# A macaron decoder layer on eight cores: the first pair of feed-forward chunks by sixteen plain block products

**Profile.** How to read it: one execution, slowest core, us unless ns; L and a number is a source line. 1 busy time by engine, 2 the same in 40 slices (tenths; PEclk the granted TensorE clock), 3 DMA queues, 4 the chain that set the end, 5 groups by cost and what they waited for, 6 DMA issues and landing times.

```text
span 1326.1 us, 14516 instructions; the slowest of 8 cores (1314.2 to 1326.4 us)
## 1 busy us (share of the span) xinstructions
PE 1241.5 (94%) x5781; PEld 1031.9 (78%) x5781; DVE 744.6 (56%) x810; ACT 524.5 (40%) x661; POOL 481.9 (36%) x347
## 2 busy tenths in 40 slices
PE   5689999999999999999996998989999998999985
PEld 4478888888888888888875887978878887767874
DVE  5553645445453645445458549961153347989777
ACT  3523232323233232323223244510146557857664
POOL 3663554536263554546234324401164432000001
PEclk9789999999999999999998998989999999999998
DMA  6421112112021111112021121105212327998994
GB/s 207 159 64 48 48 48 64 47 50 80 18 79 48 48 48 55 46 59 74 22 80 34 64 65 60 45 9 159 64 64 96 96 84 238 299 330 297 345 313 144
DMA packets 29910, 139.11 MB, mean 105 GB/s; under 512 B 3846, under 2 KB 4230, under 8 KB 21140
## 3 DMA queue, kind: packets, MB, share of 16 engines
q1 hardware_dynamic: 28660, 133.39, 31.4%
q10 hardware_dynamic: 1184, 4.81, 1.1%
HBM read 137.61 MB, written 0.52 MB: 104 GB/s over the span
## 4 chain that ended last, share of the span: by engine, by line
PE 73%; DVE 15%; DMA 5%; ACT 3%; POOL 2%; issue 2%; ACTq 0%; DVEq 0%; SPq 0%
PE banks L830 10%; PE banks L360 10%; PE banks L831 10%; PE banks L832 10%; PE banks L362 10%; PE banks L361 10%; DMA own_weights<-in_w_own 4%; DVE x_transposed L331 3%; PE banks L1342 2%; PE banks L354 2%; DVE mixer L1168 2%; DVE segments L331 2%; PE banks L1395 1%; PE banks L1538 1%; POOL segments L506 1%
## 5 line engine op out<-in xcount | busy, mean ns | idle before, releaser
L506 POOL TENSOR_TENSOR segments<-sums,segments 128x512 fp32r<-128x512 f32 x88 | 132.8, 1516 | 127.9 <-ACT segments L499 127.9
L882 DVE SCALAR_TENSOR_TENSOR x_and_later<-banks,x_and_later 128x512 f32<-128x512 f32 x176 | 121.1, 689 | 98.8 <-PE banks L362 98.7
L830 PE MATMUL banks<-x_transposed,segments 128*128 128x512 f32 x352 | 139.6, 397 | 26.4 <-DVE x_transposed L580 14.2
L360 PE MATMUL banks<-mixer_parts 128*128 128x512 f32 x352 | 138.1, 392 | 11.0 <-DVE x_and_later L882 10.4
L214 POOL TENSOR_TENSOR segments<-raw,segments 128x1024 fp32r<-128x1024 f32 x32 | 79.5, 2498 | 171.0 <-ACT segments L209 171.0
L831 PE MATMUL banks<-x_transposed,segments 128*128 128x512 f32 x352 | 139.0, 395 | 0.0
L832 PE MATMUL banks<-x_transposed,segments 128*128 128x512 f32 x352 | 138.9, 395 | 0.0
L361 PE MATMUL banks<-mixer_parts 128*128 128x512 f32 x352 | 137.7, 391 | 0.0
L362 PE MATMUL banks<-mixer_parts 128*128 128x512 f32 x352 | 137.7, 391 | 0.0
L520 POOL TENSOR_TENSOR mixer_parts<-mixer,mixer_parts 128x1024 fp32r<-128x1024 f32 x22 | 52.6, 2392 | 169.8 <-ACT mixer_parts L516 169.8
L830 PE MATMUL banks<-mixer_parts,segments 128*128 128x512 f32 x264 | 104.1, 394 | 5.8 <-issue 4.2
(11 more groups left out here) (268 smaller groups left out, 2630.3 us busy)
## 6 DMA issues: line engine op xcount, KB each, us to landing
mixer<-in_w_own SPq DMA_DIRECT2D x34, 1024.0 KB, 12.6
raw<-in_w_ffn SPq DMA_DIRECT2D x42, 512.0 KB, 4.0
own_weights<-in_w_own SPq DMA_DIRECT2D x21, 1024.0 KB, 11.6
raw<-in_w_split SPq DMA_DIRECT2D x33, 512.0 KB, 4.0
mixer<-in_w_ffn SPq DMA_DIRECT2D x24, 512.0 KB, 5.6
raw<-in_w_own SPq DMA_DIRECT2D x11, 1024.0 KB, 12.0
x_and_later<-in_x_t SPq DMA_DIRECT2D x8, 512.0 KB, 12.3
x_and_later<-in_x_nat ACTq DMA_DIRECT2D x2, 2048.0 KB, 9.1
```

Of the source, the lines that this page charges most:

```text
L360: nc.tensor.matmul(ps, lh, rh, start=start, stop=False)
L506: nc.gpsimd.tensor_tensor(lo, src, hi, ALU.subtract).then_inc(sem("f_split"), 1)
L830: nc.tensor.matmul(bank, wh[:, c], BH[j][:, k, :], start=first, stop=False, skip_group_check=True)
L882: nc.vector.scalar_tensor_tensor(out=xs, in0=down_ps(o), scalar=0.5 / ALPHA, in1=xs, op0=ALU.mult, op1=ALU.add).then_inc(sem("f_down_evac" ...
```

**Timings so far.**

| | before |
|---|---|
| time, median of 3 (range) | 1328.83 us (1327.61 to 1329.3) |
| span of the profiled execution, slowest core | 1326.1 us |
| spans of the 8 cores | 1314.2 to 1326.4 us |
| PE busy | 1241.5 us (94%), 5781 matmuls |
| DVE busy | 744.6 us (56%) |
| ACT busy | 524.5 us (40%) |
| POOL busy | 481.9 us (36%) |
| HBM read | 137.61 MB, 104 GB/s over the span |
| chain that ended last | PE 73%, DVE 15%, DMA 5%, ACT 3%, POOL 2%, issue 2% |

**Reference program.**

```python
def swiglu(x, wg, wu, wd):
    return (jax.nn.silu(x @ wg) * (x @ wu)) @ wd
...
        x = layer_norm(DEEPNORM_ALPHA * x + 0.5 * swiglu(x, ffn_wg[i, 0], ffn_wu[i, 0], ffn_wd[i, 0]),
                       ln_g[i, 0], ln_b[i, 0])
        mix = token_mix(x, w_in[i], b_in[i], b_forget[i], conv_w[i], conv_b[i], mh_norm_g[i],
                        w_branch_a[i], w_branch_b[i], w_mix_out[i])
        x = layer_norm(DEEPNORM_ALPHA * x + mix, ln_g[i, 1], ln_b[i, 1])
        x = layer_norm(DEEPNORM_ALPHA * x + 0.5 * swiglu(x, ffn_wg[i, 1], ffn_wu[i, 1], ffn_wd[i, 1]),
                       ln_g[i, 2], ln_b[i, 2])
        gate = jax.nn.sigmoid(x @ w_ple_gate[i] + b_ple_gate[i])
        x = layer_norm(DEEPNORM_ALPHA * x + gate * (p[i] @ w_ple[i]), ln_g[i, 3], ln_b[i, 3])
```

**Change tried.** For the first pair the 14 products with sums become 16 plain block products: 8 with the first half of the tokens, then 8 with the second half, each pair a = 0, a = 1 accumulated in a PSUM bank. Silu and the product with the up branch then read PSUM directly, with no copies and combinations. The block (0, 1) of the tokens is split too, as X01, in the buffer of A22's parts; `t4_op` therefore waits until X01's four products are done. The token sums stay, as later sets use them, behind the splits of the plain blocks. The transposed tokens' first half is loaded by ScalarE's queue, beside the weights on SyncE's. The down projection and all later pairs keep their work; `copy`, `combine`, `silu` and `hidden` count from the second pair. Cut to its core:

```diff
-        N_SETS, N_PROD, N_SUMS = 2 * FI, 14 * FI, 8 * FI
+        N_SETS, N_PROD, N_SUMS = 2 * FI, 8 + 14 * (FI - 1), 8 * (FI - 1)
         A11, A12, S1, S2, A22, S3, S4 = range(7)
-        ORDER = [(s, j) for j in range(7) for s in range(2)]
+        FIRST = [(s, f, a) for a in range(2) for f in range(2) for s in range(2)]
+        ORDER = list(FIRST)
         for g in range(2, N_SETS, 2):
             ORDER += [(g, A11), (g, A12)] + [(g - 1, S4)] * (g > 2) + [(g, j) for j in (S1, S2, A22, S3)]
             ORDER += [(g + 1, A11), (g + 1, A12), (g, S4)] + [(g + 1, j) for j in (S1, S2, A22, S3)]
...
-        SUM_ORDER = [(0, S1), (0, S2), (1, S1), (1, S2), (0, S4), (1, S4), (0, S3), (1, S3), (2, S1), (2, S2), (2, S3)]
+        SUM_ORDER = [(2, S1), (2, S2), (2, S3)]
...
         QUADS = [(0, 0), (1, 0), (1, 1), (0, 1)]
+        QUADS_0 = [(0, 0), (1, 0), (0, 1), (1, 1)]
         QUAD_AT = (1, 3, 2, 4)
+        BANK_0 = [{(0, 0): 0, (1, 0): 1, (0, 1): 6, (1, 1): 7}, {(0, 0): 4, (1, 0): 5, (0, 1): 2, (1, 1): 3}]
...
+        X01 = 7
+        BH.append(BH[A22])
+        BL.append(BL[A22])
...
-        B_AT = {A11: (0, 0), A12: (1, 0), S4: (1, 1)}
+        B_AT = {A11: (0, 0), A12: (1, 0), X01: (0, 1), S4: (1, 1)}
...
-        B_ORDER = (A11, A12, S1, S2, S4, A22, S3)
+        B_ORDER = (A11, A12, X01, S4, S1, S2, A22, S3)
...
-        def load_xt(sp, a, t):
...
+        def load_xt(eng, a, t):
...
-            if s >= 2:
-                g = s - 1 if s > 2 else 0
+            if s == 2:
+                sp.wait_ge(sem("f_split"), FIRST.index((0, f, 1)) + 1)
+            elif s > 2:
+                g = s - 1
                 sp.wait_ge(sem("f_sum"), sums(g, S3))
                 if f == 0:
...
             load_raw(sp, 0, 0)
-            load_xt(sp, 0, 0)
             load_raw(sp, 1, 0)
-            load_xt(sp, 1, 0)
             load_raw(sp, 0, 1)
+            load_raw(sp, 1, 1)
             load_xt(sp, 0, 1)
-            load_raw(sp, 1, 1)
             load_xt(sp, 1, 1)
...
 
+        def first_hi(act, n):
+            s, f, a = FIRST[n]
+            act.wait_ge(*fraw_in(s, f))
+            nc.scalar.copy(first_part(n)[0], quads(s)[2 * f + a]).then_inc(sem("f_hi"), 1)
+
+        def first_lo(pool, n):
+            s, f, a = FIRST[n]
+            hi, lo = first_part(n)
+            pool.wait_ge(sem("f_hi"), n + 1)
+            nc.gpsimd.tensor_tensor(lo, quads(s)[2 * f + a], hi, ALU.subtract).then_inc(sem("f_split"), 1)
...
             else:
 
-                act.wait_ge(sem("f_sum"), sums(1, S3))
-                act.wait_ge(sem("f_split"), at(1, A22) + 1)
+                act.wait_ge(sem("f_split"), len(FIRST))
...
-            a_hi(act, 0, A11)
+            load_xt(act, 0, 0)
+            load_xt(act, 1, 0)
+            first_hi(act, 0)
             b_hi(act, A11, 0)
             b_hi(act, A11, 1)
-            a_hi(act, 1, A11)
-            a_hi(act, 0, A12)
+            first_hi(act, 1)
+            first_hi(act, 2)
+            first_hi(act, 3)
             b_hi(act, A12, 0)
+            first_hi(act, 4)
             b_hi(act, A12, 1)
-            a_hi(act, 1, A12)
-            copy(act, 0, 0)
-            a_hi(act, 0, S1)
+            first_hi(act, 5)
+            first_hi(act, 6)
+            first_hi(act, 7)
+            b_hi(act, X01, 0)
+            b_hi(act, X01, 1)
+            b_hi(act, S4, 0)
+            b_hi(act, S4, 1)
             for dst, src in ((b_col, b_cols), (bif_col, b_if), (cw_col, conv_w), (cb_col, conv_b), (hide_col, seen_c),
                              (bf_col[0:H_A, :], b_forget)):
                 act.dma_start(dst, src).then_inc(sem("small_in"), 16)
             b_hi(act, S1, 0)
             b_hi(act, S1, 1)
-            copy(act, 1, 0)
-            a_hi(act, 1, S1)
+            first_silu(act, 0)
+            first_silu(act, 1)
+            hidden_hi(act, 0, 0)
+            hidden_hi(act, 0, 1)
+
+            act.wait_ge(sem("t_op"), 6)
+            act.dma_start(X[:, 0:4, :], x_nat[:, 0:4, :]).then_inc(sem("x_or_p_in"), 16)
+            a_hi(act, 2, A11, A12)
+            d_hi(act, 0, 0)
             b_hi(act, S2, 0)
             b_hi(act, S2, 1)
-            a_hi(act, 0, S2)
-            a_hi(act, 1, S2)
-            b_hi(act, S4, 0)
-            b_hi(act, S4, 1)
+            a_hi(act, 2, S1)
             b_hi(act, A22, 0)
             b_hi(act, A22, 1)
-            a_hi(act, 0, A22)
-            a_hi(act, 1, A22)
-
-            act.wait_ge(sem("t_op"), 6)
-            act.dma_start(X[:, 0:4, :], x_nat[:, 0:4, :]).then_inc(sem("x_or_p_in"), 16)
-            copy(act, 0, 1)
-            copy(act, 1, 1)
-            b_hi(act, S3, 0)
-            b_hi(act, S3, 1)
-            a_hi(act, 0, S3)
-            a_hi(act, 1, S3)
 
             act.wait_ge(sem("t_op"), 8)
             act.wait_ge(sem("b_lo"), 2 * B_ORDER.index(S4) + 2)
             act.dma_start(X[:, 4:8, :], x_nat[:, 4:8, :]).then_inc(sem("x_in"), 16)
-            a_hi(act, 0, S4)
-            a_hi(act, 1, S4)
+            first_silu(act, 2)
+            d_hi(act, 0, 1)
+            hidden_hi(act, 0, 2)
+            first_silu(act, 3)
+            b_hi(act, S3, 0)
+            b_hi(act, S3, 1)
...
+            dve.wait_ge(sem("f_mm"), 4)
             nc.vector.tensor_tensor(BF[A22][:, TWO[q], :], XQ[1, 0][:, TWO[q], :], BF[S2][:, TWO[q], :], ALU.subtract)\
                 .then_inc(sem("t_op"), 1)
...
-            for j in (A11, A12):
+            for j in (A11, A12, X01, S4):
                 b_lo(dve, j, 0)
                 b_lo(dve, j, 1)
-            sum_1_2(dve, 0)
-            combine(dve, 0, 0)
             t1_op(dve, 0)
             t1_op(dve, 1)
-            sum_1_2(dve, 1)
-            b_lo(dve, S1, 0)
-            b_lo(dve, S1, 1)
-            combine(dve, 1, 0)
             t3_op(dve, 0)
             t3_op(dve, 1)
             t2_op(dve, 0)
             t2_op(dve, 1)
-            sum_4(dve, 0)
-            sum_4(dve, 1)
+            first_hidden(dve, 0)
+            first_hidden(dve, 1)
+            b_lo(dve, S1, 0)
+            b_lo(dve, S1, 1)
+            sum_1_2(dve, 2)
             t4_op(dve, 0)
             t4_op(dve, 1)
             b_lo(dve, S2, 0)
             b_lo(dve, S2, 1)
-            b_lo(dve, S4, 0)
-            b_lo(dve, S4, 1)
+            sum_3(dve, 2)
+            first_hidden(dve, 2)
+            first_hidden(dve, 3)
             b_lo(dve, A22, 0)
             b_lo(dve, A22, 1)
-            sum_3(dve, 0)
-            sum_3(dve, 1)
             b_lo(dve, S3, 0)
             b_lo(dve, S3, 1)
-            hidden(dve, 0, 0)
-            sum_1_2(dve, 2)
-            sum_3(dve, 2)
-            combine(dve, 0, 1)
-            combine(dve, 0, 2)
-            combine(dve, 1, 1)
-            combine(dve, 1, 2)
-            combine(dve, 0, 3)
-            hidden(dve, 0, 1)
-            hidden(dve, 0, 2)
...
+        def first_silu(act, q):
+            f, h = QUADS_0[q]
+            act.wait_ge(*first_done(0, f, h))
+            nc.scalar.activation(GATE[:, f, h, :], PS[BANK_0[h][0, f]], ACT.Silu).then_inc(sem("f_silu"), 1)
+
+        def first_hidden(dve, q):
+            f, h = QUADS_0[q]
+            dve.wait_ge(sem("f_silu"), q + 1)
+            dve.wait_ge(*first_done(1, f, h))
+            nc.vector.tensor_tensor(UP[:, f, h, :], PS[BANK_0[h][1, f]], GATE[:, f, h, :], ALU.mult)\
+                .then_inc(sem("f_prod"), 1)
...
-            a_lo(pool, 0, A11)
-            a_lo(pool, 1, A11)
-            a_lo(pool, 0, A12)
-            a_lo(pool, 1, A12)
+            for n in range(len(FIRST)):
+                first_lo(pool, n)
             beside()
-            for j in (S1, S2, A22, S3, S4):
-                a_lo(pool, 0, j)
-                a_lo(pool, 1, j)
+            hidden_lo(pool, 0, 0)
+            hidden_lo(pool, 0, 1)
+            a_lo(pool, 2, A11, A12)
             d_lo(pool, 0, 0)
-            a_lo(pool, 2, A11, A12)
-            hidden_lo(pool, 0, 0)
+            a_lo(pool, 2, S1)
             d_lo(pool, 0, 1)
-            a_lo(pool, 2, S1)
-            hidden_lo(pool, 0, 1)
             hidden_lo(pool, 0, 2)
             for i in range(1, FI):
...
-            silu(act, 0, 0)
-            hidden_hi(act, 0, 0)
-            d_hi(act, 0, 0)
-            copy(act, 0, 2)
-            a_hi(act, 2, A11, A12)
-            copy(act, 1, 2)
-            silu(act, 0, 1)
-            silu(act, 0, 2)
-            d_hi(act, 0, 1)
-            a_hi(act, 2, S1)
-            silu(act, 0, 3)
-            hidden_hi(act, 0, 1)
-            hidden_hi(act, 0, 2)
             for i in range(1, FI):
                 u, g = 2 * i + 1, 2 * i + 2
                 a_hi(act, 2 * i, S2, A22, S3)
...
-                    if i and j == A12:
-
-                        pe.wait_ge(sem(f"f_comb{w}"), 4 * i - 1)
-                        if w:
-                            pe.wait_ge(sem("f_down_evac"), 16 * i)
-                    if i and j == S1:
-
-                        pe.wait_ge(sem(f"f_comb{w}"), 4 * i)
```

(114 more changed lines are left out.)

**Forecast.** TensorE was taken as the bound: 216 x 0.224 = 48.4 us from 10.5 gives 58.9, plus 2 to 3 is about 61.5 instead of 83.4, 22 us earlier; 1328.8 - 22 = 1306.8, predicted 1307 us, range 1301 to 1315.

**After the run.** New time over old: 0.9871, so faster.

| | before | after |
|---|---|---|
| time, median (range) | 1328.61 us (1327.61 to 1329.3), 4 runs | 1311.35 us (1310.29 to 1312.43), 4 runs |
| ratio, 95% interval | | 0.9871 [0.9858, 0.9884] |
| span of the profiled execution, slowest core | 1326.4 us | 1310.5 us |
| first down projection begins | 83.4 us | 65.8 us |

The kernel is 17.3 us faster.

The account below looks back on a forecast made before the run.

Parts of the forecast that it names:

- The cost of two more products: On TensorE in the first pair: two more plain products cost 24 matmuls, 5.4 us.
- The gain reaching the end: Behind the first down projection: dense and TensorE-bound work, so the 22 us gained should reach the end, 1306.8 us.
- The fear that an in-order queue holds up the next pair's splits or the down weights: ScalarE's and VectorE's queues: a blocked head holds those splits until all products are done; about 1334 us, slower 0.03.
- The start term: TensorE's first products from 10.5 us: 2 to 3 us added for lower clock and small waits, down projection at 61.5.
- 31.8 us of listed idle time: TensorE before the first down projection: waits for token sums and splits 14.8, GpSimd's weight-sum splits 12.8, issue 4.2 us.
- 30 us lost in the stretch: TensorE, 10.5 to 83.4 us: 192 matmuls would need 43.0 us at dense pace but take 72.9.

**Why the prediction was right, and where a term was off.**

The change makes the first pair of feed-forward chunks by 16 plain block products instead of 14 products of Strassen's scheme in Winograd's form, ten of which need sums of weight or token blocks. The kernel went from 1328.61 to 1311.35 us, ratio 0.9871 [0.9858, 0.9884]. The prediction was 1307 us, range 1301 to 1315, faster with a chance of 0.95.

**The main cause: no product of the first pair waits for a sum any more, nor for a combination of results.** Before, 192 matmuls took 72.9 us from the first one to the first down projection, at 83.4 us, and after 216 take 55.6, to 65.8 us. Inside the stretch TensorE's idle time fell from 21.3 to 2.6 us: 12.8 us were behind a split of a weight sum on GpSimd, 4.3 behind splits of tokens and token sums, and 4.2 behind a combination of results on VectorE. With one wait for a token sum put back ahead of the ninth product, the time rose by 7.0 us, which shows that such a wait is paid in full. Two rivals fell. With the loads put back on one queue in their old order the gain stayed (ratio 0.9869). With the token sums moved ahead of the later splits on VectorE, but still read by no product of the pair, nothing changed (down projection at 65.6 us).

**What is open: how the gain splits over the waits.** The 12.8 us were the wait for one split that took 10.9 us, beside an unbroken row of VectorE's operations; the shortest of these splits took 1.27 us. In the profiled execution six cores had it and two had not, and on those two the down projection began at 76.7 and 78.4 us instead of 83.4. By this an estimated 5 to 7 us of the slowest core's 17.6 belong to the long split. No run kept the sums and removed only this split, the wait for a combination or the order of VectorE's queue, so what a smaller change would have brought is not known.

**The cost of two more products was right.** The prediction counted 24 more matmuls at 0.224 us, 5.4 us, against the gain. With four products made twice, 48 matmuls added 10.9 us to the stretch and 11.2 us to the time, 0.23 us each.

**The gain reaching the end was right.** The prediction said that what follows the down projection's start is bound by TensorE. The down projection begins 17.6 us earlier and the time is 17.3 us lower. Over eight kernels its start moved between 61.7 and 87.5 us, and the rest of the span stayed between 1242.6 and 1245.2 us. The fear that an in-order queue holds up the next pair's splits or the down weights did not come true: those splits ended 14 and 7 us before they were wanted.

**The start term was mis-sized, by about 4 us.** The prediction let products run from 10.5 us with 2 to 3 us for a low clock and small waits, and put the down projection at 61.5 us. The loss was 55.6 - 216 x 0.224 = 7.2 us. The second half of the first token block, on ScalarE's queue, came at 13.4 us, as it shared the DMA engines with four weight loads on SyncE's: a gap of 2.6 us inside the first product. Six matmuls before the gap and 12 behind it started 0.43 us apart or a little more, which makes 4.1 us; the other 0.5 us is a spacing of 0.227 instead of 0.224 us. That the load order made the gap is shown by the run with all loads on one queue in the order of need: the half came at 10.2 us, there was no gap, only six matmuls were slow, the down projection began at 61.7 us and the time was 1309.3 us. The loads of the change alone, put into the kernel before, made it slower: ratio 1.004 [1.0025, 1.0054].

**One number was misread on the way.** The prediction set 31.8 us of listed idle time beside 30 us lost in the stretch, as if one explained the other. But 10.5 us of them are the wait for the first data, which lies before the stretch. The idle time in it was 21.3 us. Most of the other 8.6 us is the low clock: 33 matmuls of the stretch started about 0.43 us apart, 33 x 0.2 = 6.6 us (mean granted clock 0.79 from 26 to 83.4 us). The sum did not depend on it, as it was made from the count of matmuls at full pace.

**What to carry to other kernels.**

Where the arithmetic saved (two products, 5.4 us) is less than the waits that come with it (21.3 us idle, and 8.6 us of mostly low clock), do the start of a pipeline the plain way and make the sums beside it. But first look at every core and at what each wait is behind: here the longest was one split of 10.9 us that two cores did not have. Price an idle gap on TensorE with its slow restart: here 4.8 us of waiting cost 7.5. Order the first loads by the order in which the engine reads them: here a second queue brought no rate, and with it the second piece that was wanted came 3.2 us later.

**What the runs showed of the hardware that was not expected.**

The granted clock reads 1.00 in every trace while the first matmuls run, although they start 0.43 us apart, the spacing of the 1.2 GHz level. Behind a gap both readings occur at this spacing: 1.00 in the changed kernel (15.7 to 20.8 us), 0.50 in the run with the token sums ahead (18 to 20 us) and in the run with one wait put back (44.4 to 49.4 us). At the start the spacing has to be read, not the column; why they differ was not found out. The Trainium skill, page "TensorE: Matmul & The Clock Gate", section "What's actually happening", says that "the default state is throttled, and activity releases the throttle"; the first matmuls of these traces agree in their spacing. In the run with loads by need only six matmuls of the slowest core, from 11.3 us, were slow before the pace rose to 0.23 us, and up to 13 on the others; with the 2.6 us gap it was six and then twelve more.

GpSimd's subtraction of 128x512 took 1.27 us at its shortest and 10.9 us on six cores of the kernel before. On the slowest core VectorE ran operations back to back from 34.9 to 46.4 us, and on all six cores the long subtraction ended 1.1 us after VectorE's row did. On the two other cores no such subtraction took over 2.3 us in that stretch, but some of VectorE's operations took longer: 3.4 to 4.5 us for two instead of 2.35. That the two engines held each other up is read from these times; no run tested it by itself.
